# One score product per level over mixed keys, and token choice on two half lists

**Profile.** How to read it: one execution, slowest core, us unless ns; L and a number is a source line. 1 busy time by engine, 2 the same in 40 slices (tenths; PEclk the granted TensorE clock), 3 DMA queues, 4 the chain that set the end, 5 groups by cost and what they waited for, 6 DMA issues and landing times.

```text
span 1937.3 us, 22183 instructions
## 1 busy us (share of the span) xinstructions
PE 1731.6 (89%) x8487; PEld 1435.0 (74%) x8487; DVE 1090.8 (56%) x1178; ACT 753.2 (39%) x853; POOL 274.5 (14%) x254
## 2 busy tenths in 40 slices
PE   6599999999999989999999989804999999999990
PEld 1478898898888758888777768703888888888870
DVE  1524544454432162234454355496988989889874
ACT  2431232222222222121121133322777777777752
POOL 0001202002000100001111110050211212112103
PEclk9798999999999989999999999856999999999995
DMA  8030000000103011224334433362999999999985
GB/s 302 28 114 17 28 22 28 22 23 22 33 28 96 27 50 49 69 62 125 116 108 125 136 105 131 125 244 88 373 400 389 399 400 387 400 387 398 398 300 187
DMA packets 152123, 326.51 MB, mean 169 GB/s; under 512 B 8930, under 2 KB 71026, under 8 KB 152050
## 3 DMA queue, kind: packets, MB, share of 16 engines
q1 hardware_dynamic: 147444, 308.74, 43.2%
q0 software_dynamic: 4608, 16.78, 3.4%
HBM read 300.32 MB, written 25.17 MB: 168 GB/s over the span
## 4 chain that ended last, share of the span: by engine, by line
PE 76%; DVE 12%; DMA 6%; ACT 2%; issue 2%; SPq 1%; POOL 1%; DVEq 0%; ACTq 0%; POOLq 0%
PE bank L943 9%; PE bank L945 9%; PE bank L944 9%; PE bank L694 5%; PE bank L695 5%; PE bank L696 5%; DMA r_v<-in_w_in 5%; PE bank L647 3%; PE bank L857 3%; PE bank L858 3%; PE bank L859 3%; PE bank L744 3%; PE bank L743 2%; DVE r_oa L1564 2%; PE bank L662 2%
## 5 line engine op out<-in xcount | busy, mean ns | idle before, releaser
L1649 DVE TENSOR_TENSOR w_lo<-r_w,w_hi 128x2048 fp32r<-128x2048 f32 x186 | 424.4, 2289 | 60.9 <-ACT w_hi L1243 60.9
L1243 ACT CAST w_hi<-r_w 128x2048 fp32r<-128x2048 f32 x186 | 356.1, 1915 | 87.5 <-PE bank L945 87.5
L943 PE MATMUL bank<-w_hi,m_x 128*128 128x512 f32 x512 | 206.0, 402 | 0.0
L945 PE MATMUL bank<-w_hi,m_x 128*128 128x512 f32 x512 | 200.8, 392 | 0.0
L944 PE MATMUL bank<-w_lo,m_x 128*128 128x512 f32 x512 | 200.3, 391 | 0.0
L1348 DVE TENSOR_TENSOR wm<-r_v,wm 128x512 fp32r<-128x512 f32 x72 | 59.4, 828 | 219.4 <-ACT wm L1028 219.3
L857 PE MATMUL bank<-h_hi,wm 128*128 128x512 f32 x384 | 155.1, 404 | 13.6 <-ACT r_v L1190 8.1
L694 PE MATMUL bank<-h_hi,wz 128*128 128x512 f32 x384 | 156.4, 407 | 9.5 <-DVE wz L1341 9.5
L1028 ACT CAST wm<-r_v 128x512 fp32r<-128x512 f32 x72 | 43.2, 620 | 306.2 <-DMA r_v<-in_w_in 213.7
L695 PE MATMUL bank<-h_lo,wz 128*128 128x512 f32 x384 | 151.8, 395 | 0.0
L696 PE MATMUL bank<-h_hi,wz 128*128 128x512 f32 x384 | 151.6, 395 | 0.0
(11 more groups left out here) (279 smaller groups left out, 3549.2 us busy)
## 6 DMA issues: line engine op xcount, KB each, us to landing
r_w<-in_exp_w SPq DMA_DIRECT2D x192, 1024.0 KB, 10.3
r_v<-in_w_in SPq DMA_DIRECT2D x112, 256.0 KB, 2.9
r_c<-in_ada_w SPq DMA_DIRECT2D x16, 1024.0 KB, 5.5
r_v<-in_w_branch SPq DMA_DIRECT2D x24, 256.0 KB, 6.5
r_w<-in_ada_w SPq DMA_DIRECT2D x2, 2048.0 KB, 11.6
r_v<-in_ada_w SPq DMA_DIRECT2D x2, 2048.0 KB, 19.9
moe<-r_w SPq DMA_DIRECT2D x8, 512.0 KB, 4.0
r_v<-in_x SPq DMA_DIRECT2D x8, 512.0 KB, 5.0
```

Of the source, the lines that this page charges most:

```text
L943: nc.tensor.matmul(bank[:], x_hi, whi[to][:, k, cut], start=first, stop=False)
L945: mm = nc.tensor.matmul(bank[:], x_lo, whi[to][:, k, cut], start=False, stop=last)
L1243: nc.scalar.copy(whi[slot(u)], raw[slot(u)]).then_inc(hi_done, 1)
L1649: nc.vector.tensor_tensor(wlo[slot(u)], raw[slot(u)], whi[slot(u)].bitcast(F32), ALU.subtract).then_inc(lo_done, 1)
```

**Timings so far.**

| | before |
|---|---|
| time, median of 3 (lowest to highest) | 1938.72 us (1938.64 to 1939.52) |
| profiled execution: its own time, span | 1939.18 us, 1937.3 us |
| granted TensorE clock, mean | 0.946 |
| busy: TensorE, its weight loads | 1731.6 us (89%), 1435.0 us (74%) |
| busy: VectorE, ScalarE, GpSimd | 1090.8, 753.2, 274.5 us |
| chain that ended last | PE 76%, DVE 12%, DMA 6%, ACT 2% |

**Task.**

```python
def hgrn_scan(q, v, log_f, s0):            # 1024 tokens, 4 heads of 128, chunks; run forward and backward
    def step(state, inp):
        qc, vc, lfc = inp
        kc = -jnp.expm1(lfc)
        b = jnp.cumsum(lfc, axis=2)
        o_inter = jnp.einsum('bhtk,bhkv->bhtv', qc * jnp.exp(b), state)
        diff = b[:, :, :, None, :] - b[:, :, None, :, :]
        decay = jnp.where(tri, jnp.exp(jnp.where(tri, diff, 0.0)), 0.0)
        scores = jnp.einsum('bhtk,bhsk,bhtsk->bhts', qc, kc, decay)
        o_intra = jnp.einsum('bhts,bhsv->bhtv', scores, vc)
...
def expert_choice_moe(h, router_w, w13, w2):          # 16 experts, 1024 tokens
    cap = CAPACITY_FACTOR * t_len // N_EXPERTS          # 128
    affinity = jax.nn.softmax((h @ router_w).astype(jnp.float32), axis=-1)
    gate, idx = lax.top_k(affinity.transpose(0, 2, 1), cap)
    xe = jax.vmap(lambda hb, ib: hb[ib])(h, idx)
    a, b = jnp.split(jnp.einsum('becd,edf->becf', xe, w13), 2, axis=-1)
    y = jnp.einsum('becf,efd->becd', jax.nn.silu(a) * b, w2) * gate[..., None].astype(h.dtype)
    return jax.vmap(lambda ib, yb: jnp.zeros((t_len, d), yb.dtype).at[ib.reshape(-1)].add(yb.reshape(-1, d)))(idx, y)
```

**Patch.** At levels 2 to 7, ScalarE writes a tile KM of mixed keys: for each block of the level, the forward keys (from X2) in its first half and the backward keys (from X1) in its second. TensorE then makes one matmul per chunk of 128 columns, its moving operand alternating between the backward and the forward queries every m columns. X1 and X2 trade places in memory for that. Level 1 stays as it was. In token choice each row of 1024 is laid out as two rows of 512 on 32 partitions; the best 128 of each half are taken, the lists are also written back to front, and the first list is joined with the reversed second by a maximum, which keeps the best 128 of both.

```diff
-            hb.append(dict(X1=r[:, 0:2048].rearrange("p (c a t) -> p c a t", c=NT, a=2),
-                           X2=r[:, 2048:4096].rearrange("p (c a t) -> p c a t", c=NT, a=2),
+            hb.append(dict(X1=r[:, 2048:4096].rearrange("p (c a t) -> p c a t", c=NT, a=2),
+                           X2=r[:, 0:2048].rearrange("p (c a t) -> p c a t", c=NT, a=2),
+                           X=r[:, 0:8192],
                            F=r[:, 4096:6144],
+                           KM=r[:, 5120:6144].rearrange("p (c t) -> p c t", c=NT),
                            A=r[:, 6144:7168].rearrange("p (c t) -> p c t", c=NT)))
...
-        aff, aff2 = r_v[0:NE, 0:1024], r_v[0:NE, 1024:2048]
+        prob_turn = r_v[:, 2944:3072].rearrange("p (t h e) -> p h t e", t=4, h=2)
+        lanes = 2 * NE
+        aff, aff2 = r_v[0:lanes, 0:HALF], r_v[0:lanes, HALF:2 * HALF]
...
+        def keys_at(h, l, j):
+            return 2 * ((LEVELS - 1) * h + (l - 2)) + j + 1
+        def both(B, ch, m):
+            at, step = ch * 2 * P + P, 2048 - P + m
+            cut = B["X"][:, at:at + 2 * step].rearrange("p (two s) -> p two s", two=2)[:, :, 0:P]
+            return cut.rearrange("p two (b g) -> p b two g", g=2 * m)[:, :, :, 0:m]
...
                         pe.wait_ge(x_ready, x_at(h, max(l - 1, 0), j))
+                        if l > 1:
+                            pe.wait_ge(keys_mixed, keys_at(h, l, j))
...
-                            nc.tensor.matmul(o[:, :, 1, :], B["X2"][:, ch, 0, :], qf[:, :, 1, :], start=True, stop=True)
-                            mm = nc.tensor.matmul(o[:, :, 0, :], B["X1"][:, ch, 1, :], qb[:, :, 0, :], start=True, stop=True)
+                            if l == 1:
...
+                            else:
+                                mm = nc.tensor.matmul(o, B["KM"][:, ch, :], both(B, ch, m), start=True, stop=True)
...
-                    for j in range(2):
-                        bank = claim(G, st + (j,))
-                        for t in range(4):
-                            mm = turn(bank[0:NE, t * P:(t + 1) * P], prob[:, 4 * j + t, :])
-                        mm.then_inc(G.full, 1)
+                    bank = claim(G, st)
+                    for t in range(4):
+                        mm = turn(bank[0:lanes, t * P:(t + 1) * P], r_v[:, 2944 + t * lanes:2944 + (t + 1) * lanes])
+                    mm.then_inc(G.full, 1)
...
+                elif kind == "level" and st[2] < LEVELS:
+                    _, h, l = st
+                    B = hb[h % 2]
+                    blocks = lambda x: x.rearrange("p c (b two m) -> p c b two m", two=2, m=1 << l)
+                    if l == 1:
+                        act.wait_ge(x_ready, x_at(h, l, 1))
+                    for j in range(2):
+                        cut = slice(4 * j, 4 * j + 4)
+                        act.wait_ge(x_ready, x_at(h, l, j))
+                        mixed = blocks(B["KM"][:, cut, :])
+                        nc.scalar.copy(mixed[:, :, :, 0, :], blocks(B["X2"][:, cut, 0, :])[:, :, :, 0, :])
+                        nc.scalar.copy(mixed[:, :, :, 1, :], blocks(B["X1"][:, cut, 1, :])[:, :, :, 1, :]).then_inc(keys_mixed, 1)
...
-                    nc.vector.tensor_copy(topf, topi).then_inc(chosen, 1)
+                    nc.vector.tensor_copy(topf, topi)
+                    nc.vector.tensor_copy(topv_back, topv[:, ::-1])
+                    nc.vector.tensor_copy(topf_back, topi[:, ::-1]).then_inc(chosen, 1)
...
+                    v_first, v_second = two_v[:, 0:NE], two_v[:, 3 * NE:4 * NE]
+                    i_first, i_second = two_i[:, 0:NE], two_i[:, 3 * NE:4 * NE]
+                    nc.vector.tensor_copy(two_v, take(G, st + (0,))[:, 0:4 * NE])
+                    step(nc.vector.tensor_copy(two_i, take(G, st + (1,))[:, 0:4 * NE]))
+                    nc.vector.tensor_tensor(first_wins[:], v_first, v_second, ALU.is_ge)
+                    nc.vector.tensor_tensor(gates[:], v_first, v_second, ALU.max).then_inc(G.freed(st + (0,)), 1)
+                    step(nc.vector.tensor_scalar(i_second, i_second, float(HALF), None, ALU.add))
+                    step(nc.vector.copy_predicated(i_second, first_wins[:], i_first))
+                    nc.vector.tensor_copy(idx[:], i_second).then_inc(G.freed(st + (1,)), 1)
```

More of the change, by code:

```diff
@@ L317, in build @@
         psumm = sb("psumm", [P, NT])
-        aff, aff2 = r_v[0:NE, 0:1024], r_v[0:NE, 1024:2048]
-        topv, topf = r_v[0:NE, 2048:2048 + CAP], r_v[0:NE, 2048 + CAP:2048 + 2 * CAP]
-        topi = r_v[0:NE, 2048 + 2 * CAP:2048 + 3 * CAP].bitcast(U32)
+        prob_turn = r_v[:, 2944:3072].rearrange("p (t h e) -> p h t e", t=4, h=2)
+        lanes = 2 * NE
+        aff, aff2 = r_v[0:lanes, 0:HALF], r_v[0:lanes, HALF:2 * HALF]
+        topv, topf, topv_back, topf_back = (r_v[0:lanes, 1024 + CAP * i:1024 + CAP * (i + 1)] for i in range(4))
+        topi = r_v[0:lanes, 1024 + 4 * CAP:1024 + 5 * CAP].bitcast(U32)
+        two_v, two_i = (r_v[:, 1664 + 64 * i:1728 + 64 * i] for i in range(2))
+        first_wins = sb("first_wins", [P, NE], U8)
         gates = sb("gates", [P, NE])
@@ L406, in build @@
                     G.plan(st + (j,), "act" if j else "dve")
-            elif k in ("router_turn", "choose_turn"):
+            elif k == "router_turn":
+                G.plan(st, "dve")
+            elif k == "choose_turn":
                 for j in range(2):
@@ L421, in build @@
         z_hi_done, z_lo_done, z_used = sem("z_hi_done"), sem("z_lo_done"), sem("z_used")
-        x_ready = sem("x_ready")
+        x_ready, keys_mixed = sem("x_ready"), sem("keys_mixed")
         kc_ready = sem("kc_ready")
@@ L742, in _ @@
                             qb = B["X2"][:, ch, 1, :].rearrange("p (b two m) -> p b two m", two=2, m=m)
-                            nc.tensor.matmul(o[:, :, 1, :], B["X2"][:, ch, 0, :], qf[:, :, 1, :], start=True, stop=True)
-                            mm = nc.tensor.matmul(o[:, :, 0, :], B["X1"][:, ch, 1, :], qb[:, :, 0, :], start=True, stop=True)
+                            if l == 1:
+                                nc.tensor.matmul(o[:, :, 1, :], B["X2"][:, ch, 0, :], qf[:, :, 1, :], start=True, stop=True)
+                                mm = nc.tensor.matmul(o[:, :, 0, :], B["X1"][:, ch, 1, :], qb[:, :, 0, :], start=True, stop=True)
+                            else:
+                                mm = nc.tensor.matmul(o, B["KM"][:, ch, :], both(B, ch, m), start=True, stop=True)
                         mm.then_inc(L.full, 1)
@@ L903, in _ @@
                     pe.wait_ge(r_prob, 1)
-                    for j in range(2):
-                        bank = claim(G, st + (j,))
-                        for t in range(4):
-                            mm = turn(bank[0:NE, t * P:(t + 1) * P], prob[:, 4 * j + t, :])
-                        mm.then_inc(G.full, 1)
+                    bank = claim(G, st)
+                    for t in range(4):
+                        mm = turn(bank[0:lanes, t * P:(t + 1) * P], r_v[:, 2944 + t * lanes:2944 + (t + 1) * lanes])
+                    mm.then_inc(G.full, 1)
                 elif kind == "choose_turn":
                     pe.wait_ge(chosen, 1)
-                    for j, src in enumerate((topv, topf)):
+                    for j, (list_, back) in enumerate(((topv, topv_back), (topf, topf_back))):
                         bank = claim(G, st + (j,))
-                        turn(bank[:, 0:NE], src, NE).then_inc(G.full, 1)
+                        turn(bank[:, 0:lanes], list_, lanes)
+                        turn(bank[:, lanes:2 * lanes], back, lanes).then_inc(G.full, 1)
             pe.wait_ge(*S2.drained(("o_turn", H - 1, 1)))
@@ L1621, in _ @@
                     step(nc.vector.reciprocal(psumm[:], psumm[:]))
-                    nc.vector.tensor_tensor(prob, prob, psumm[:].rearrange("p (t o) -> p t o", o=1).to_broadcast([P, NT, NE]),
+                    nc.vector.tensor_tensor(prob_turn, prob.rearrange("p (h t) e -> p h t e", h=2),
+                                            psumm[:].rearrange("p (h t o) -> p h t o", h=2, o=1).to_broadcast([P, 2, 4, NE]),
                                             ALU.mult).then_inc(r_prob, 1)
                 elif kind == "router_turn":
[L1625 to L1628, removed]
+                    nc.vector.tensor_copy(aff, take(G, st)[0:lanes, :]).then_inc(G.freed(st), 1)
+                    dve.wait_ge(*G.drained(st))
                 elif kind == "choose":
@@ L1637, in _ @@
                         a, b = b, a
-                    nc.vector.tensor_copy(topf, topi).then_inc(chosen, 1)
+                    nc.vector.tensor_copy(topf, topi)
+                    nc.vector.tensor_copy(topv_back, topv[:, ::-1])
+                    nc.vector.tensor_copy(topf_back, topi[:, ::-1]).then_inc(chosen, 1)
                 elif kind == "choose_turn":
-                    nc.vector.tensor_copy(gates[:], take(G, st + (0,))[:, 0:NE]).then_inc(G.freed(st + (0,)), 1)
```

(3 more changed lines are left out.)

**Effect.**

| | before | after |
|---|---|---|
| time, median (lowest to highest) | 1938.68 us (1938.58 to 1939.52), 4 runs | 1869.92 us (1868.76 to 1870.15), 4 runs |
| span of the profiled execution | 1937.3 us | 1866.9 us |
| mean granted TensorE clock | 0.946 | 0.953 |
| busy: TensorE, VectorE, ScalarE | 1731.6, 1090.8, 753.2 us | 1684.3, 1067.4, 784.9 us |
| TensorE matmul records | 8487 | 8101 |

What follows compares the result with a forecast made beforehand. The prediction took TensorE to set the pace in the levels, and token choice to hold it idle for 61.08 us. 1938.7 - 40 (levels) - 24 (token choice) = 1874 us, range 1864 to 1892.

Steps and rivals of the forecast that it cites:

- TensorE sets the pace of the levels, and halving the products halves a level: Recurrence levels: TensorE is busy 105.94 of 109.00 us per head; merging matmuls cuts a level from 3.6 to 1.8 us.
- The rival: Levels with copies kept but narrow products back: gain from tile placement or engine order, well under 1910 us; no chance given.
- Reading in short runs from two places might go at half speed: Levels' moving operand: half speed alone about 1918 us, with 1.5 us waits per level 1951 us; chance of slower 0.025.
- A narrow product costs as much as a wide one: TensorE matmuls in the levels: 64 columns follow after 0.22 us, 128 columns take 0.24 us.
- The hop: TensorE's wait for VectorE's update and four ScalarE copies, 1.5 us a level: hidden except mainly in head 0, 3 us off.
- Token choice gives 24 us: Token choice: 48 half-list passes save 25.4 us, reversed copies and join add some 2, one copy fewer returns 0.7.
- The experts only shift: Experts, behind token choice: its 24 us saving falls ahead of them, so they only shift.
- the term of the levels: Six levels of four heads: 24 x 1.8 = 43 us removed, less 3 us for the hop, leaving 40 us.

**Why the prediction came close, and where it missed.**

The kernel got 68.8 us faster, 1938.7 to 1869.9 us, where 1874 us was forecast. The main cause is TensorE's work in the levels of the recurrence: a product of 64 columns costs it as much as one of 128, and the change replaces two by one in 24 levels. With the levels changed alone the kernel took 1894.2 us beside 1940.4 us before. The other part is token choice, on VectorE and with TensorE idle: changed alone it gave 1913.9 us. Two things that the prediction put at nothing, the merge stage and TensorE's granted clock, brought some 7 us more, and the added wait cost more than was taken off for it; so it is in part luck that the total came within about 4 us.

- *TensorE sets the pace of the levels, and halving the products halves a level.* It held. From the product ahead of a level to the one behind it is 1.93 us instead of 3.72, a head takes 98.26 instead of 108.96 us at equal clock, and all of the difference is busy time of TensorE. With the copies and waits kept but the two narrow products put back, the heads behind the first took 108.96 and 108.94 us, as before the change, and the kernel 1917.2 us, beside 1913.9 us with token choice changed alone. The rival, a gain from the new placement of the tiles or from the order of the engines, falls with that.
- *Reading in short runs from two places might go at half speed.* It doesn't: 2.09 us for eight products in runs of two elements against 1.95 us in longer runs.
- *A narrow product costs as much as a wide one.* Shown twice: by the narrow products put back, and with half of the moving columns left out, where the changed kernel still took 1869.7 us and TensorE's level 1.93 us. The cause was not the weight loads alone, as I then expected: with 64 weight columns and 128 moving ones the eight products of a level still took 1.96 us, and the kernel 1879.1 us. Shortening one operand of a float32 product leaves the spacing of 0.225 us; whether it falls when both are short wasn't run. The Trainium skill, page "TensorE: Matmul & The Clock Gate", section "Back-to-back issue gap", says that in a stream of weight loads and matmuls the spacing is set by both operations together; these two runs agree with it. The Trainium skill, the same page, section "LDWEIGHTS (loading the stationary operand)", puts a load at its columns over 1.2 GHz, 107 ns for 128. A float32 product shows two such records here, so an estimate from that page of the Trainium skill is 213 ns for its loads, beside the 225 ns from product to product. In the trace a load record lasts 192 ns, and 137 ns with 64 columns: the difference of 55 ns agrees with that rule of the Trainium skill, by which 64 columns are an estimated 53 ns, but the products' spacing didn't follow it.
- *The hop, TensorE's added wait for ScalarE's copies, is hidden but for head 0, where it costs about 2 us, and a little elsewhere, 3 us in all.* The four copies of a level take 1.6 us (0.40 us each), near the 1.5 us that were estimated, and the place held: head 1 took 98.26 us with the copies and without them. The size of the added waiting was too small: TensorE's idle time in head 0 grew from 3.7 to 8.3 us, by 4.6 us. Without the copies and the wait for them that head took 92.05 us against 94.48, so the copies cost 2.4 us; its idle time was still 5.4 us, as the halved products no longer cover VectorE's own update at a level that follows the last one directly.
- *Token choice gives 24 us.* From the first pass to the first gather it is 61.2 us before and 36.9 after, 24.2 us; the transpose ahead of it, with one copy fewer, gives 0.8 us more. A pass over 512 elements takes 0.68 us, as was taken from an elementwise operation of that length, and the 48 passes together save 25.6 us; the reversed copies and the join take 1.4 us of it. No cost of the doubled partitions (32 instead of 16) can be seen in the 0.68 us.
- *The experts only shift.* Nearly: they take 1.0 us longer. The products at the low clock level (0.43 us apart) last until 1338.7 us before, 2.3 us after the experts' first, and until 1269.8 us after the change, 4.8 us after it.
- *The step that missed is the term of the levels, 40 us forecast against 46 measured (46.2 us by the medians with the levels alone).* At equal granted clock the recurrence gives 38.5 us, by the heads of the whole change beside those of the kernel with token choice alone: 10.7 us in each of the last three heads and 6.3 in the first. This is the part that the forecast was about, and of it 40 us was 1.5 too much, for the waiting in head 0. What made it 46 lies outside: 3.0 us by which the recurrence of before ran at a lower granted clock, which fell away as well where the levels weren't touched, and 4.1 us of the merge stage. The 0.8 us ahead of the recurrence say nothing, as that stretch ends at 146.0 to 147.6 us in six kernels that don't differ in it.

The merge stage, before, after the change, and with token choice alone (start and end, length, then the busy time of TensorE, its weight loads, VectorE, ScalarE and GpSimd with the number of instructions, then the granted clock):

```profile
719.00:1138.20 419.20, 405.71 (x1744) 330.02 (x1744) 167.20 (x209) 80.98 (x133) 47.33 (x32) 0.99 0.34 104
```

```profile
676.30:1091.40 415.10, 404.15 (x1745) 329.36 (x1745) 167.29 (x209) 81.42 (x133) 47.33 (x32) 0.99 0.35 105
```

```profile
716.50:1135.80 419.30, 407.15 (x1744) 331.40 (x1744) 167.00 (x209) 81.24 (x133) 47.34 (x32) 0.98 0.35 104
```

Of the 4.1 us, 1.6 are busy time of TensorE for the same matmuls (405.7 against 404.2 us) and 2.5 are idle time (13.5 against 10.9 us). The 419.3 us with token choice alone look like the stage of before but aren't: TensorE is idle for 1.3 us less and busy for 1.4 us more, at a lower clock (0.98). In the three kernels with the shorter recurrence the stage takes 415.1, 414.1 and 414.7 us, with 10.9 to 11.5 us idle, and with copies and narrow products 416.6 us, with 12.2 us idle. TensorE's waits there, before the change and after it (us in total, times, longest):

```profile
PE bank L857 <- ACT r_v L1190: 8.1, 6, 2.6
PE bank L857 <- DVE wm L1348: 5.5, 1, 5.5
```

```profile
PE bank L881 <- ACT r_v L1226: 5.7, 4, 1.9
...
PE bank L881 <- DVE wm L1384: 5.1, 1, 5.1
```

They are 2.8 us shorter after (10.8 against 13.6 us), so the idle part is these short stalls, which landed elsewhere; ScalarE's casts in this stage wait 210 us in all for weight transfers (214 before). Why the stalls move is open: no run tested it, and the kernel with copies and narrow products, which starts the stage latest, also has shorter ones, so an earlier start alone doesn't explain it.

**What to carry to other kernels.**

Price a small matmul by what its start-to-start spacing shows, not by its columns: float32 products with 128 weight columns followed each other at 0.225 us for 64 as for 128 moving columns, so two that share a contraction are worth merging even if another engine has to lay out a common operand. Whether the extra hop costs anything is read from where TensorE has no other work between the levels: here in one head of four, where the copies cost 2.4 us. There a shorter product also uncovers the engine behind it, which made the added idle time 4.6 us. Where one engine scans long rows on few partitions while the others wait for it, half rows on twice the partitions shorten the wait: here from 61.2 to 36.9 us, with the join. And before a few us are put down to a change, compare the granted clock of the stretches: an untouched recurrence took 432.2 us in one trace and 429.2 in another.

**What the runs showed of the hardware.**

- Loading 64 instead of 128 weight columns between products of 128 made a level's group 0.28 us longer from the product before to the one behind (2.21 against 1.93 us), though each load record got 55 ns shorter, and the kernel about 9 us slower.
- TensorE's granted clock falls at some of its short waits, and not behind the same ones in each kernel. In the kernel after the change TensorE waits 2.78 us once per head, for a semaphore that VectorE's queue sends. Behind the wait of head 1 the products of 512 columns go 0.43 us apart (clock 0.50), behind the same wait of head 2 at most 0.31 and then 0.23 (clock 1.00):

```profile
323.45 1.77 PE L805 MATMUL bank<-r_v,r_w 128*128 128x128 f32 x12 [2.78 <-DVEq L1499]
...
325.45 0.63 PE L714 MATMUL bank<-h_lo,wz 128*128 128x512 f32 x1
325.88 0.63 PE L715 MATMUL bank<-h_hi,wz 128*128 128x512 f32 x1
```

```profile
421.70 1.60 PE L805 MATMUL bank<-r_v,r_w 128*128 128x128 f32 x12 [2.78 <-DVEq L1499]
423.07 0.48 PE L713 MATMUL bank<-h_hi,wz 128*128 128x512 f32 x1
```

  The clock fell at this wait in all four heads before the change, in three with token choice alone, and in two after the whole change. Head 2 took 96.66 us at a mean of 1.00 after the change, and 98.29 us at 0.98 in the kernel without the copies: one such fall costs about 1.6 us, so a stretch should be compared only with one of equal clock.
- A moving operand in runs of two float32 elements, read from two places in turn, costs 7% (2.09 against 1.95 us per eight products of 128 columns); runs of four and more cost nothing. With 64 columns in runs of two from one place nothing was lost (1.90 us), as the product doesn't go by its moving columns there.
